# Second MLP matmul of a two-layer trunk as seven block products per half block

**Profile.** The page is one execution under the profiler, slowest core; times in us unless marked ns, Lnnn a source line. Parts: engine busy times, 40 slices in busy tenths (PEclk is TensorE's granted clock), DMA queues, the critical chain, the costliest instruction groups (busy, mean ns, idle before and its releaser), DMA issues.

```text
span 2461.3 us, 35407 instructions
## 1 busy us (share of the span) xinstructions
PE 2383.1 (97%) x12740; PEld 1996.1 (81%) x12740; DVE 1053.4 (43%) x1646; ACT 616.5 (25%) x1148; POOL 639.7 (26%) x481
## 2 busy tenths in 40 slices
PE   6999989989999999999979999899899999999999
PEld 6988878888888888888879888788888888888887
DVE  4048753363343333433440587433633334334333
ACT  4133432231212212112141333321322121121221
POOL 4245322221222212212132452321222122122220
PEclk9999989999999999999989999799999999999999
DMA  6222232211111111111142231322111111111111
GB/s 252 89 66 85 87 107 65 94 52 35 51 51 49 52 35 51 51 34 51 53 139 82 69 97 68 107 85 73 52 47 50 39 51 51 34 51 51 49 36 68
DMA packets 83357, 166.83 MB, mean 68 GB/s; under 512 B 18004, under 2 KB 45268, under 8 KB 83160
## 3 DMA queue, kind: packets, MB, share of 16 engines
q1 hardware_dynamic: 68056, 142.78, 17.6%
q10 hardware_dynamic: 15232, 23.16, 2.6%
HBM read 138.56 MB, written 31.54 MB: 69 GB/s over the span
## 4 chain that ended last, share of the span: by engine, by line
PE 93%; issue 2%; DVE 2%; ACT 1%; POOL 1%; ACTq 1%; DVEq 0%; SPq 0%; POOLq 0%
PE ps L878 85%; PE ps L974 1%; PE ps L1050 1%; PE ps L1044 1%; PE ps L1073 1%; PE ps L869 1%; PE ps L1074 1%; PE ps L1002 1%; DVE y L1180 1%; PE ps L989 1%; PE ps L1046 1%; PE ps L1081 0%; PE ps L964 0%; POOL wlo L770 0%; PE ps L1055 0%
## 5 line engine op out<-in xcount | busy, mean ns | idle before, releaser
L710 POOL TENSOR_TENSOR wlo<-raw,whi 128x1024 fp32r<-128x1024 f32 x152 | 368.4, 2441 | 1202.9 <-ACT whi L445 1202.6
L878 PE MATMUL ps<-hTh,whi 128*128 128x512 f32 (+1 forms) x1472 | 574.9, 391 | 0.0
L878 PE MATMUL ps<-hTl,whi 128*128 128x512 f32 (+1 forms) x1472 | 568.2, 386 | 0.0
L878 PE MATMUL ps<-hTh,wlo 128*128 128x512 f32 (+1 forms) x1472 | 565.9, 384 | 0.0
L1500 DVE TENSOR_TENSOR xs<-ps,xs 128x512 f32<-128x512 f32 x512 | 353.6, 691 | 319.2 <-PE ps L878 314.5
L878 PE MATMUL ps<-wlo,Uh 128*128 128x512 f32 x1024 | 405.4, 396 | 0.0
L878 PE MATMUL ps<-whi,Uh 128*128 128x512 f32 x1024 | 403.5, 394 | 0.0
L878 PE MATMUL ps<-whi,Ul 128*128 128x512 f32 x1024 | 403.2, 394 | 0.0
L678 ACT ACTIVATE rel<-ps 128x512 f32<-128x512 f32 x128 | 76.5, 597 | 1084.6 <-PE ps L878 1084.6
L878 PEld LDWEIGHTS ps<-hTh,wlo 128*128 128x128 f32 x1472 | 277.6, 189 | 62.0
L878 PEld LDWEIGHTS ps<-hTh,whi 128*128 128x128 f32 x1472 | 277.4, 188 | 61.0 <-issue 1.4
(11 more groups left out here) (168 smaller groups left out, 2572.3 us busy)
## 6 DMA issues: line engine op xcount, KB each, us to landing
raw<-in_wstream SPq DMA_DIRECT2D x168, 512.0 KB, 3.3
raw<-in_wtoken SPq DMA_DIRECT2D x20, 516.0 KB, 5.1
zD<-zst ACTq DMA_DIRECT2D x80, 129.0 KB, 1.8
xt<-out_y SPq DMA_DIRECT2D x16, 512.0 KB, 3.4
out_y<-xs SPq DMA_DIRECT2D x16, 512.0 KB, 2.6
zq<-zD SPq DMA_DIRECT2D x16, 320.0 KB, 2.8
xs<-in_x ACTq DMA_DIRECT2D x8, 512.0 KB, 10.9
out_y<-in_x ACTq DMA_DIRECT2D x8, 512.0 KB, 19.5
```

What stands on the lines that cost most here:

```text
L710: nc.gpsimd.tensor_tensor(lo_ap, raw[slot][:, 0:D], hi_ap.bitcast(F32), ALU.subtract).then_inc(w_lo, 1)
L878: mm = pe.matmul(out_ap, a, b, start=(c == 0), stop=(c == n - 1))
```

**Starting point.**

| what | value |
|---|---|
| time, median of 3 runs | 2462.45 us (2461.91 to 2463.81) |
| span of the profiled execution | 2461.3 us |
| PE busy | 2383.1 us, 97% of the span |
| DVE busy | 1053.4 us, 43% |
| ACT busy | 616.5 us, 25% |
| POOL busy | 639.7 us, 26% |
| mean granted TensorE clock | 0.978 |
| share of PE in the chain that ended last | 93%, of it L878 85% |

**Task.**

```python
def reference(x, norm1_g, w_in, conv_w, conv_b, gate_b, mlstm_norm_g, q_norm_g, k_norm_g, sinks, w_out, norm2_g, w_ff1, w_ff2):
    ...
    for l in range(DEPTH):                      # 2 layers; x is 1024 x 1024, float32
        h = _rmsnorm(x, norm1_g[l])
        z = h @ w_in[l]
        ...
        x = x + jnp.concatenate([hm, ha], axis=-1) @ w_out[l]

        h2 = _rmsnorm(x, norm2_g[l])
        x = x + jnp.square(jax.nn.relu(h2 @ w_ff1[l])) @ w_ff2[l]     # w_ff1 1024 x 4096, w_ff2 4096 x 1024
    return x
```

**Patch.** The second matmul takes each chunk in two half blocks of 512 rows. Within a half block, 512 rows x 256 hidden columns of the hidden block and 256 x 1024 of the weights are each cut into 2 x 2 blocks, and the output is formed by seven block products instead of eight, with sums and differences of the blocks ahead of it (four on the hidden side for each half block, four on the weight side for each chunk, on VectorE) and a high and a low part of each of the seven operands. A block product is 6 matmuls of 512 columns into two PSUM banks. Products 0 and 2 start banks 2 and 4 afresh and product 1 bank 0; products 3, 5 and 6 go on summing in bank 0 and product 4 in bank 4. After each product one VectorE add over two banks takes the running sum to the tile of xs that it belongs to. `FILL` puts the 48 matmuls of the first MLP matmul, for the same half of the next chunk, after the seventh product. New buffers for the operands are laid over memory that the mixer uses; outputs are stored by half blocks. Not shown: the allocation of buffers, some semaphores of the mixer that are merged into one, and the start of each layer's MLP.

```diff
+        U_AT = (2, 0, 4, 5, 6, 1, 3)
+        W_AT = ((1, 0), (0, 0), 0, 1, (1, 512), (0, 512), 2)
+        BANK = (2, 0, 4, 0, 4, 0, 0)
+        TILE2 = ((0, 0), (0, 0), (2, 512), (0, 512), (0, 512), (2, 512), (2, 0))
...
+                def load_w1(p, a):
+                    sp.dma_start(raw1[a][:], wstream[l, p * 4 + (UB + UC + a)]).then_inc(m1_raw[a], 16)
+                def load_w2(p):
+                    for a in range(2):
+                        sp.dma_start(raw2[:, a, :], wstream[l, p * 4 + (UB + UC + 2 + a)]).then_inc(m2_raw, 16)
+                load_w1(0, 0); load_w1(0, 1); load_w2(0)
                 barrier(sp, p_sp, (p_pe, p_act, p_dve, p_pool), l * PHASES + 3)
-                with sp.Fori(1, CH) as c:
-                    for k in range(RING):
-                        sp.wait_ge(w_lo, l * U + (c * RING + k) + (UA + UB + UC + 1))
-                        sp.dma_start(raw[(1 + k) % RING][:, 0:D], wstream[l, (c * RING + k) + (UB + UC)]
-                                     ).then_inc(s_raw[(1 + k) % RING], 16)
-                for t in range(NT):
-                    sp.wait_ge(f_acc, l * (16 * CH) + ((CH - 1) * 16 + (2 * t + 2 + 4)))
-                    sp.dma_start(out_t[t], xs[:, t, :]).then_inc(s_spill, 16)
+                for a in range(2):
+                    sp.wait_ge(m1_lo, l * HALVES + (a + 1))
+                    load_w1(1, a)
+                def stream(p, more):
+                    sp.wait_ge(m2_lo, l * (7 * CH) + (p * 7 + 7))
+                    load_w2(p + 1)
+                    if more:
+                        for a in range(2):
+                            sp.wait_ge(m1_lo, l * HALVES + (p * 2 + (3 + a)))
+                            load_w1(p + 2, a)
+                with sp.Fori(0, CH - 2) as p:
+                    stream(p, True)
+                stream(CH - 2, False)
+                for b in range(2):
+                    sp.wait_ge(f_acc, l * (7 * HALVES) + (7 * (HALVES - 1 + b) + 1))
+                    for t in range(4):
+                        sp.dma_start(out_t[b * 4 + t], xs[:, b * 4 + t, :]).then_inc(s_spill, 16)
...
+                def w1_hi(p, a, first):
+                    act.wait_ge(m1_raw[a], l * (16 * CH) + (p * 16 + 16))
+                    if not first:
+                        act.wait_ge(f_u, l * (2 * HALVES) + (p * 4 + (a - 1)))
+                    nc.scalar.copy(w1h[:, a, :], raw1[a][:]).then_inc(m1_hi, 1)
+                def w2_hi(p, r, first):
+                    if r in (0, 1, 4):
+                        act.wait_ge(m2_raw, l * (32 * CH) + (p * 32 + 32))
+                    else:
+                        act.wait_ge(m2_sum, l * (4 * CH) + (p * 4 + {2: 1, 5: 2, 3: 3, 6: 4}[r]))
+                    if not first:
+                        act.wait_ge(f_y, l * (7 * HALVES) + (p * 14 + (r - 5)))
+                    nc.scalar.copy(w2h[:, r, :], w2_from(r)).then_inc(m2_hi, 1)
+                def hidden(p, b, a, bank):
+                    n = l * (2 * HALVES) + (p * 4 + (2 * b + a))
+                    act.wait_ge(f_u, n + 1)
+                    act.wait_ge(u_lo, l * (2 * HALVES) + (p * 4 + (2 * b - 1)))
+                    nc.scalar.activation(uq[b][:, a, :], ps[:, bank, :], ACT.Relu).then_inc(f_rel, 1)
+                    act.wait_ge(f_rel, n + 1)
+                    nc.scalar.activation(uq[b][:, a, :], uq[b][:, a, :], ACT.Square).then_inc(f_sq, 1)
...
+                def u_his(p, b, first):
+                    act.wait_ge(u_sum, l * (4 * HALVES) + (p * 8 + (4 * b + 4)))
+                    if not first:
+                        act.wait_ge(f_y, l * (7 * HALVES) + (p * 14 + (7 * b - 7 + 1)))
+                    nc.scalar.copy(uh[b][:, 0:4, :], uq[b][:].rearrange("p a (h c) -> p (a h) c", c=256)).then_inc(u_hi, 1)
+                    nc.scalar.copy(uh[b][:, 4:7, :], uS[:]).then_inc(u_hi, 1)
...
+                def halves(p, more, most):
+                    if most:
+                        w1_hi(p + 1, 1, False)
+                    u_his(p, 1, False)
+                    if most:
+                        hidden(p + 1, 0, 0, 6)
+                        hidden(p + 1, 0, 1, 7)
+                        w2_hi(p + 1, 0, False); w2_hi(p + 1, 1, False)
+                        u_his(p + 1, 0, False)
+                        w2_hi(p + 1, 2, False)
+                        hidden(p + 1, 1, 0, 6)
+                        if more:
+                            w1_hi(p + 2, 0, False)
+                        for r in range(3, 7):
+                            w2_hi(p + 1, r, False)
+                        hidden(p + 1, 1, 1, 7)
+                with act.Fori(0, CH - 2) as p:
+                    halves(p, True, True)
+                halves(CH - 2, False, True)
+                halves(CH - 1, False, False)
...
+                def w2_lo(p, r):
+                    pool.wait_ge(m2_hi, l * (7 * CH) + (p * 7 + (r + 1)))
+                    nc.gpsimd.tensor_tensor(w2l[:, r, :], w2_from(r), w2h[:, r, :].bitcast(F32), ALU.subtract).then_inc(m2_lo, 1)
...
-                    else:
-                        for k in range(4):
-                            n = l * (4 * CH) + c * 4 + k
-                            s = 1 + k % 2
-                            o = (k // 2) * 512
-                            if k < 2:
-                                pe.wait_ge(w_lo, l * U + c * 4 + (FB + k + 1 + RING))
-                            pe.wait_ge(f_ub, n - 3 + 2)
-                            mm = three(ps[:, k, :],
-                                       [(whi[s][:, q * P:(q + 1) * P], wlo[s][:, q * P:(q + 1) * P], hTh[:, q, o:o + 512], hTl[:, q, o:o + 512])
-                                        for q in range(KT)])
...
+                def hidden_part(p, b, c0, n):
+                    for c in range(c0, c0 + n):
+                        a, k, j = c // 24, (c % 24) // 3, c % 3
+                        if c % 24 == 0:
+                            pe.wait_ge(f_rel, l * (2 * HALVES) + (p * 4 + (2 * b + a - 1)))
+                            if b == 0:
+                                pe.wait_ge(m1_lo, l * HALVES + (p * 2 + (a + 1)))
+                        w = (w1h, w1h, w1l)[j][:, a, k * P:(k + 1) * P]
+                        x = (hTh, hTl, hTh)[j][:, k, b * 512:(b + 1) * 512]
+                        mm = pe.matmul(ps[:, 6 + a, :], w, x, start=(c % 24 == 0), stop=(c % 24 == 23))
+                        if c % 24 == 23:
                             mm.then_inc(f_u, 1)
-                    pe.wait_ge(w_lo, l * U + c * 4 + (FB + 4 + RING))
-                    for t in range(NT):
-                        if t % 4 == 0:
-                            pe.wait_ge(f_ul, l * (4 * CH) + c * 4 + (2 if t == 0 else 4))
-                            pe.wait_ge(f_uh, l * (4 * CH) + c * 4 + (2 if t == 0 else 4))
-                        for n in range(2):
-                            y = l * (16 * CH) + c * 16 + (t * 2 + n)
-                            pe.wait_ge(f_acc, y + 1)
-                            mm = three(ps[:, 4 + (t * 2 + n) % 4, :],
-                                           [(Uh[:, a, t * P:(t + 1) * P], Ul[:, a, t * P:(t + 1) * P],
-                                             whi[(3 + a) % 4][:, n * 512:(n + 1) * 512], wlo[(3 + a) % 4][:, n * 512:(n + 1) * 512]) for a in range(2)])
-                            mm.then_inc(f_y, 1)
-                mlp(0, True)
-                with pe.Fori(1, CH) as c:
-                    mlp(c, False)
+                def product(p, b, r):
+                    base = l * (7 * HALVES) + (p * 14 + 7 * b)
+                    if r == 0:
+                        pe.wait_ge(u_lo, l * (2 * HALVES) + (p * 4 + (2 * b + 3)))
+                    if b == 0:
+                        pe.wait_ge(m2_lo, l * (7 * CH) + (p * 7 + (r + 1)))
+                    if r in (1, 3, 4, 5, 6):
+                        pe.wait_ge(f_acc, base + {1: 1, 3: 3, 4: 4, 5: 5, 6: 7}[r])
+                    for tp in range(2):
+                        us = slice(tp * P, (tp + 1) * P)
+                        h_, l_ = uh[b][:, U_AT[r], us], ul[b][:, U_AT[r], us]
+                        for j, (u, w) in enumerate(((h_, w2h), (h_, w2l), (l_, w2h))):
+                            mm = pe.matmul(ps[:, BANK[r] + tp, :], u, w[:, r, :], start=(r < 3 and j == 0), stop=(j == 2),
+                                           skip_group_check=True)
+                    mm.then_inc(f_y, 1)
+                FILL = (0, 0, 0, 0, 0, 0, 48)
+                def halves(p, more):
+                    for b in range(2):
+                        c = 0
+                        for r in range(7):
+                            product(p, b, r)
+                            if more:
+                                hidden_part(p + 1, b, c, FILL[r])
+                                c += FILL[r]
+                pe.wait_ge(f_rel, l * (2 * HALVES) + 4)
+                alone(pe)
+                with pe.Fori(0, CH - 1) as p:
+                    halves(p, True)
```

(254 more changed lines are left out.)

36 lines of the change are left out of this document (removed).

**Forecast.** TensorE was taken to bound the MLP, its matmuls running without a gap. From 2462 us, fewer matmuls (-89), bank waits (+112) and edges (+24) gave 2509 us, expected between 2480 and 2530, with a 0.88 chance of slower.

**Effect.** Run time went up by 2.6%.

The changed kernel takes 2525.14 us (median of 4 runs, 2524.72 to 2530.08) against 2462.69 us for the kernel before (4 runs): 62.5 us longer, a ratio of 1.0257 with a 95% interval of 1.0245 to 1.027. The span of the profiled execution is 2522.8 us against 2461.3 us, so 61.5 us are to be found in the traces.

The account below looks back on a forecast made before the run.

Parts of the forecast that it names:

- 384 matmuls fewer: Second MLP matmul: 84 instead of 96 matmuls per chunk, 384 fewer in all, -89 us if nothing waits.
- The waits for the shared banks: Products 3, 5 and 6 wait for adds reading bank 0: about 1.75 us per half block, x64 = +112 us.
- The last chunk without a fill: Each layer's last chunk: no filling matmuls between its halves, so second-operand preparation stands open, about 6 us x 2.
- A layer's start: Start of each layer's MLP: part of the same operand preparation shows, about 2.5 us x 2.
- The last store: End of the kernel: the last store waits for four tiles at once, about 7 us.
- Preparation fits behind the fill: VectorE's and ScalarE's preparation otherwise fits behind 11 us of filling matmuls, with about 3 us to spare.
- the other side: Adds release banks earlier, seven products run nearly gapless, only edges count: about 2397 us; chance of faster 0.08.
- the edges: Last chunk of each layer, layer starts and last store: estimated together at +24 us.

**Why the prediction was right, and where its terms were off.**

Main cause of the slower time: the last of the seven block products goes on with a running sum in a PSUM bank, and may start only when VectorE's add of the product before it has read that bank; no other matmul stands between the two, because all 48 matmuls of the next chunk's first MLP matmul (the fill) come behind the last product. TensorE stands still 1.48 us in each of 64 half blocks and loses 0.11 us more after it, about 100 us in all, which is more than the 89 us that the fewer matmuls save. With eight of the filling matmuls moved into that place and nothing else changed the kernel took 2429.4 us instead of 2525.1; with that product in a bank of its own and the order untouched, which leaves the running sum out of the last add, it took 2424.9 us.

The forecast was slower, 2509 us between 2480 and 2530; it is slower, 2525.1 us. The cause was foreseen. That the sum came within 16 us is in part luck: 34 us that the matmuls gained by a faster pace, which was not foreseen, stood against some 50 us of costs that were left out or put too low. By terms of the forecast:

- **384 matmuls fewer, -89 us.** Right in number. But the remaining ones, which the prediction took at the old pace, also run faster: before, the matmuls of 512 columns in the MLP loop came 0.2328 us apart on average, now the fill and the first three products come every 0.2267 us. Over the 5568 matmuls of the two loops that is 5568 x 0.0061 = 34 us gained.
- **The waits for the shared banks, +112 us, 1.75 us per half block.** The mechanism held, and so did the waits themselves: the last product was forecast to wait 1.5 us and waits 1.48, the fourth and the sixth product were to lose 0.1 us each and lose 0.16 and 0.11 on average, together 1.75 us as forecast. Missing was what follows a wait: 0.11 us before the next matmul, three times, and a slower pace of the ones behind it, 0.10 us per half block. With the fill spread over all three places where a product waits, the kernel took 2394.9 us: 130.2 us went, 2.17 us per half block that has a fill, instead of 1.75. The Trainium skill, "TensorE: Matmul & The Clock Gate", in its table of specifications, says that TensorE's queue pulls weight loads ahead of matmuls in flight; the trace agrees where nothing waits (the next weight load starts with the running matmul, both at 910.50 us), while the load for a waiting product starts only with it (915.46 and 915.47 us). That this late load is what costs the 0.11 us was not tested.
- **The last chunk without a fill, 6 us per layer.** Right for the wait: TensorE waited 12.0 us in two waits for the low parts of the second half block's operands. Left out was the clock behind it, as after the wait at a layer's start (below).
- **A layer's start, 2.5 us per layer.** The worst-sized term. From the norm ahead of the MLP to the first product it is 8.2 us longer in each layer (45.15 against 36.96 us in the first). In ScalarE's order the relu that frees TensorE's banks stands behind the splits of the first product's operands, and those wait for VectorE's sums; TensorE waited 15.7 us for that relu in two waits. VectorE's four sums of 256 columns are slow there: 5.87 us together, against 1.68 us in the loop. All four lie in the chain of waits there, so they make up 4.2 of the 8.2 us.

The four sums at the start of layer 0, from the timeline of VectorE; GpSimd at the same time; and the same four sums in the loop, where GpSimd stands idle (start us, us, engine, line, instruction).

```profile
537.36 1.51 DVE L1603 TENSOR_TENSOR uS<-uq 128x256 f32<-128x256 f32 x1
538.80 1.51 DVE L1604 TENSOR_TENSOR uq<-uq 128x256 f32<-128x256 f32 x1
540.23 1.48 DVE L1607 TENSOR_TENSOR uS<-uS,uq 128x256 f32<-128x256 f32 x1
541.75 1.37 DVE L1609 TENSOR_TENSOR uS<-uq,uS 128x256 f32<-128x256 f32 x1
```

```profile
535.26 3.33 POOL L912 TENSOR_TENSOR w2l<-tS,w2h 128x512 fp32r<-128x512 f32 x2 [18.45 <-ACT w2h L700]
538.55 2.88 POOL L912 TENSOR_TENSOR w2l<-raw,w2h 128x512 fp32r<-128x512 f32 x2
541.39 1.44 POOL L912 TENSOR_TENSOR w2l<-tS,w2h 128x512 fp32r<-128x512 f32 x1
```

```profile
924.27 0.41 DVE L1603 TENSOR_TENSOR uS<-uq 128x256 f32<-128x256 f32 x1
924.60 0.42 DVE L1604 TENSOR_TENSOR uq<-uq 128x256 f32<-128x256 f32 x1
924.94 0.42 DVE L1607 TENSOR_TENSOR uS<-uS,uq 128x256 f32<-128x256 f32 x1
925.39 0.43 DVE L1609 TENSOR_TENSOR uS<-uq,uS 128x256 f32<-128x256 f32 x1
```

Beside GpSimd's low parts a sum takes 1.37 to 1.51 us, alone 0.41 to 0.43 us. The Trainium skill, "SBUF — State Buffer", section "Who interferes with whom", says that a VectorE instruction with two inputs in SBUF contends with a GpSimd instruction that reads SBUF; the trace agrees with these numbers. Not every such overlap slows VectorE: in the loop the low parts of L1617 that begin just before one of GpSimd's subtractions (905.55 against 905.71 us) keep their 0.95 us, and GpSimd's takes 1.96 us instead of 1.29. That removing GpSimd's work would bring those 4.2 us per layer back was not tried.

TensorE's first matmuls behind the wait of 7.87 us (start us, us, engine, line, instruction):

```profile
548.12 0.79 PE L1229 MATMUL ps<-w2h,uh 128*128 128x512 f32 x1 [7.87 <-ACT uq L714]
548.71 0.63 PE L1229 MATMUL ps<-w2l,uh 128*128 128x512 f32 x1
549.14 0.63 PE L1229 MATMUL ps<-w2h,ul 128*128 128x512 f32 x1
```

These waits cost more than they last. After TensorE had stood idle for 7.87 us the granted clock was 0.50, the level of 1.2 GHz, from 548.2 to 551.3 us, and the matmuls came every 0.427 us; after the 5.98 us of idleness in the last chunk it was 0.50 from 1245.2 to 1248.0 us. That is about 1.8 us each time, 7 us over the four waits. Before, the same place had no wait and a clock of 1.00 (538.6 to 545.0 us).

- **The last store, 7 us.** 4.1 us at the end of the kernel, and 4.1 us at the border of the two layers, where SyncE issues four stores in a row: 8 us.
- **Preparation fits behind the fill with 3 us to spare.** Right: in the half block from 911.34 us the last low part for the next one (L1617) ends at 930.35 us, and the next half block's first product starts at 933.81 us.

Together: the two loops of products and fill grew by 34.6 us (710.2 against 692.9 us per layer), the starts by 16.4, the ends by 8.1, and the mixer stages by 2.4 us, which is the 61.5 us of the spans. Within the loops the fewer matmuls and the faster pace give back 89 + 34 us, and waits take 158 us: 130 for banks in the half blocks with a fill, 12 for the operands of the last half blocks, and the rest, some 16, lies in the bank waits of the last chunks, which have no fill (9), and in the lower clock behind the four long waits (7). The prediction's time for the other side, 2397 us with gapless products, was close to what the kernel with the spread fill measured, 2394.9 us; there the faster pace and the edges, which cost more than forecast, nearly cancel.

**What to carry to other kernels.**

Where matmuls go on with a sum that another engine must read in between, count the round trip (here 1.48 us of idle TensorE: 0.2 us until the add starts, 1.22 us for the add, and the release) and put at least that much independent TensorE work between the two products; eight matmuls of 0.227 us were enough here, and seven in the order that spread the fill. A saving in matmuls is worth its full size only if the order of the rest still hides the adds: the same seven products cost 2.6% with all the filling work behind them and gained 2.8% with it spread over the three places that wait.

**What was not expected of the hardware.**

Matmuls of the same shape (512 columns, a new 128x128 weight load each) ran at two paces at the same granted clock of 1.00 (900 to 946 us in both kernels): one every 0.2267 us, and one every 0.233 us. In the changed kernel a slower pace begins behind a product that waited for a semaphore, at 0.236 us on average, and is back at 0.227 after about ten matmuls; with the fill spread and no waits in the loop, all matmuls of a half block came every 0.2267 us. The kernel before ran its whole MLP loop at 0.2328 us although TensorE did not wait there, and the mixer's matmuls of 512 columns come every 0.233 us in the changed kernel too (0.2331 us from 200 to 250 us). What sets the pace stays open.
